# Column token order and host-made layouts in the dense stage of a hybrid encoder layer

**Trace summary.** How to read it: one execution, slowest core, us unless ns; L and a number is a source line. 1 busy time by engine, 2 the same in 40 slices (tenths; PEclk the granted TensorE clock), 3 DMA queues, 4 the chain that set the end, 5 groups by cost and what they waited for, 6 DMA issues and landing times.

```text
span 1311.9 us, 13711 instructions
## 1 busy us (share of the span) xinstructions
PE 1162.6 (89%) x5680; PEld 593.1 (45%) x5680; DVE 291.4 (22%) x472; ACT 196.1 (15%) x366; POOL 123.6 (9%) x60
## 2 busy tenths in 40 slices
PE   7999988998869989999979988997898899789874
PEld 6786876897743333334324322432332243234221
DVE  2014587745640020011002000200200020020005
ACT  4333434124100010010000001000000000010003
POOL 3412233511102100000000000000000000000003
PEclk9999999999769999999999999999999999999998
DMA  9513112047549999999999999999999999999992
GB/s 318 140 65 129 64 65 97 1 193 288 195 157 409 425 427 427 428 428 429 428 429 426 430 428 427 429 428 429 426 430 429 427 429 428 429 426 430 430 425 109
DMA packets 50908, 438.03 MB, mean 334 GB/s; under 512 B 6575, under 2 KB 11966, under 8 KB 25406
## 3 DMA queue, kind: packets, MB, share of 16 engines
q1 hardware_dynamic: 45760, 432.09, 79.0%
q10 hardware_dynamic: 5118, 5.52, 1.7%
HBM read 435.50 MB, written 2.11 MB: 334 GB/s over the span
## 4 chain that ended last, share of the span: by engine, by line
PE 71%; DMA 16%; DVE 6%; ACT 3%; issue 1%; POOL 1%; POOLq 0%; SPq 0%; DVEq 0%; ACTq 0%
PE bank L940 24%; DMA ring<-in_w_exp 16%; PE bank L962 16%; PE bank L899 5%; PE bank L972 4%; PE bank L663 3%; PE bank L668 3%; PE bank L665 3%; PE bank L652 2%; PE bank L644 1%; ACT yt L614 1%; PE bank L949 1%; PE bank L725 1%; PE bank L774 1%; PE bank L776 1%
## 5 line engine op out<-in xcount | busy, mean ns | idle before, releaser
L940 PE MATMUL bank<-ring,yt 128*64 128x512 f32 x2048 | 452.5, 595 | 43.3 <-DMA ring<-in_w_exp 43.3
L940 PEld LDWEIGHTS bank<-ring,yt 128*64 128x64 f32 x2048 | 142.9, 137 | 335.3 <-issue 256.3
L962 PE MATMUL bank<-ring,yt 128*64 128x512 f32 x992 | 221.0, 596 | 29.4 <-ACT yt L614 22.5
L962 PEld LDWEIGHTS bank<-ring,yt 128*64 128x64 f32 x992 | 72.2, 137 | 158.3 <-issue 121.4
L1229 DVE TENSOR_TENSOR work<-bank,work 128x512 f32<-128x512 f32 x32 | 22.1, 692 | 444.9 <-PE bank L940 444.9
L611 ACT ACTIVATE work<-bank 128x512 f32<-128x512 f32 x32 | 19.1, 597 | 550.9 <-PE bank L940 550.9
L379 POOL TENSOR_SCALAR stat<-stat 128x1 f32<-128x1 f32 x3 | 1.7, 554 | 867.1 <-ACT work L629 867.1
L1235 DVE TENSOR_TENSOR xT<-bank,xT 128x512 f32<-128x512 f32 x64 | 44.3, 692 | 165.3 <-PE bank L972 165.3
L899 PE MATMUL bank<-yt,res 128*128 128x128 f32 x512 | 63.7, 285 | 13.3 <-DVE yt L1215 13.3
L899 PEld LDWEIGHTS bank<-yt,res 128*128 128x128 f32 x512 | 60.7, 198 | 25.6 <-DVE xT L1235 17.7
L372 POOL TENSOR_TENSOR piece<-ring,piece 128x1024 fp32r<-128x1024 f32 x24 | 58.2, 2430 | 146.3 <-ACT piece L447 146.3
(11 more groups left out here) (147 smaller groups left out, 962.2 us busy)
## 6 DMA issues: line engine op xcount, KB each, us to landing
ring<-in_w_exp SPq DMA_DIRECT2D x182, 2048.0 KB, 30.2
ring<-in_w_exp SPq DMA_DIRECT2D x16, 1024.0 KB, 32.9
ring<-in_w_in SPq DMA_DIRECT2D x5, 2048.0 KB, 8.8
ring<-in_w_mix_out SPq DMA_DIRECT2D x2, 2048.0 KB, 7.6
res<-in_x SPq DMA_DIRECT2D x4, 512.0 KB, 5.2
ring<-in_w_in SPq DMA_DIRECT2D x4, 512.0 KB, 8.6
ring<-in_w_mem_k SPq DMA_DIRECT2D x1, 2048.0 KB, 8.9
ring<-in_w_mem_v SPq DMA_DIRECT2D x1, 2048.0 KB, 8.7
```

Source lines behind the costliest of these rows:

```text
L940: mm = nc.tensor.matmul(bank[2 * g + n % 2][64 * c:64 * c + 64, :], xeT[:, kk, 64 * e:64 * e + 64], exp_rhs(j, first, k, c), start=kk == 0 ...
L962: mm = nc.tensor.matmul(bank[5][64 * n:64 * n + 64, :], hidT[:, s, 64 * c:64 * c + 64], exp_rhs(j, first, s, n), start=(g, c, s) == (0, 0, ...
```

**Timings so far.**

| what | value |
|---|---|
| time, median of 3 runs | 1312.36 us (1312.35 to 1313.83) |
| time of the profiled execution | 1313.94 us |
| span in the profile | 1311.9 us |
| busy: TensorE matmul, weight load | 1162.6 us (89%), 593.1 us (45%) |
| busy: VectorE, ScalarE, GpSimd | 291.4 us (22%), 196.1 us (15%), 123.6 us (9%) |
| DMA | 438.03 MB, mean 334 GB/s |
| chain that ended last | TensorE 71%, DMA 16%, VectorE 6%, ScalarE 3% |

**Computes.**

```python
# D_MODEL 1024, SEQ 512 (a grid of 8 rows x 64 columns), 8 heads of 64, window 8 rows x 16 columns
proj = x @ w_in                                   # q, k, v, b_gate, c_gate, h, 512 columns each
scores = einsum('bhrqjk', q, k_rows) * Dh**-0.5 + bias(rpb)
scores = where(col_mask, scores, finfo.min)       # each query sees 16 columns of all 8 rows
y_na   = softmax(scores) @ v_rows
y_conv = b_gate * short_conv(c_gate * h, conv_w)  # 3 taps along the 512 tokens
x = LN1(alpha*x + concat(y_na, y_conv) @ w_mix_out)
x = LN2(alpha*x + cross_attention(x, mem))        # 4 heads of 128, 256 memory rows
x = LN3(alpha*x + expert_choice_moe(x))           # 16 experts, 64 tokens each
```

**Patch.** Tokens are ordered by column, then row, so a group of 16 columns is 128 consecutive tokens and a key chunk is a plain slice (the edge chunk two slices). The host reorders x, also hands it in transposed, and reorders the output back. mem comes in transposed; the dense weights come in contiguous chunks; bias and mask come as one 128 x 6144 table (3 MB). The transposes of x, mem and V fall away: x is split straight from SBUF, and V is projected with the tokens as the stationary side, four key chunks in four banks. A head's scores use its own 64 partitions of Q and K, the two heads of a unit in two banks. Bias, mask and maximum become one VectorE operation per head. The residual copy of x is loaded at the end of the attention. The convolution's taps reach 8 tokens away, with two small operations for the column ends.

```diff
+            def split_x(a):
+                k = slice(2 * a, 2 * a + 2)
+                act.wait_ge(x_in[a], 16)
+                nc.scalar.activation(x_hi[:, k, :], x_raw[:, k, :], ACT.Copy).then_inc(x_hi_act, 1)
+            split_x(0)
             split(0)
+            split_x(2)
             split(1)
-            load_small()
...
-                for j in range(2):
-                    h = slice(64 * j, 64 * j + 64)
-                    last = nc.scalar.activation(qz[h, 2 * n + j, :].rearrange("p (g r c) -> p g r c", g=4, r=ROWS),
-                                                pj[n % 2][h, :].rearrange("p (r g c) -> p g r c", r=ROWS, g=4),
-                                                ACT.Copy, scale=NAD ** -0.5)
-                last.then_inc(proj_kept[n % 2], 1)
-            load_bias()
+                nc.scalar.activation(qT[:, n, :], pj[n % 2][:, :], ACT.Copy, scale=NAD ** -0.5)\
+                    .then_inc(proj_kept[n % 2], 1)
+            load_small()
...
             for p in range(8):
                 from_x(p)
-            pe.wait_ge(mem_in, 16)
-            for t in range(MT):
-                for a in range(2):
-                    turn(TN_MEM + 2 * t + a, [(mem_tok[:, t, P * k:P * k + P], P, P) for k in range(4 * a, 4 * a + 4)])
-            for p in range(8, 12):
-                from_x(p)
-            for m in range(4):
-                pe.wait_ge(proj_kept[m % 2], (8 + m) // 2 + 1)
-                turn(TN_V + m, [(uT[:, m, P * a:P * a + P], P, P) for a in range(4)])
+            for p in V_PIECES:
+                v_from_x(p)
...
+                for j in range(2):
+                    for a in range(4):
+                        nc.tensor.matmul(px[a][:, :], key_x(0, k0 + j, a), hi[:, j, :], start=k0 + j == 0, stop=False)
+                        nc.tensor.matmul(px[a][:, :], key_x(1, k0 + j, a), hi[:, j, :], start=False, stop=False)
...
                 if u >= 2:
-                    pe.wait_ge(scores_kept[u % 2], u // 2)
-                for j in range(2):
-                    q = qz[:, 2 * hp + j, P * g:P * g + P]
-                    for a in range(2):
-                        mm = nc.tensor.matmul(ps[u % 2][:, M * j + P * a:M * j + P * a + P], q,
-                                              key_tokens(kT[:, hp, :], (g + a) % 4), start=True, stop=True)
+                    pe.wait_ge(maxed, u - 1)
+                for a in range(2):
+                    for j in range(2):
+                        h = slice(64 * j, 64 * j + 64)
+                        at = M * (u % 2) + P * a
+                        mm = nc.tensor.matmul(ps[j][:, at:at + P], qT[h, hp, P * g:P * g + P],
+                                              key_tokens(kT[h, hp, :], (g + a) % 4), start=True, stop=True)
...
-            nc.vector.memset(qz, 0.0).then_inc(zeroed, 1)
...
+            def low_x(a):
+                k = slice(2 * a, 2 * a + 2)
+                nc.vector.tensor_tensor(x_lo[:, k, :], x_raw[:, k, :], x_hi[:, k, :].bitcast(F32), ALU.subtract)\
+                    .then_inc(x_lo_kept, 1)
...
-                for a in range(2):
-                    last = nc.vector.tensor_tensor(by_chunk(flat, a), by_chunk(ps[b][:, :], a), window(u, a), ALU.add)
-                last.then_inc(scores_kept[b], 1)
-                dve.wait_ge(scores_kept[b], u // 2 + 1)
-                for a in range(2):
-                    last = nc.vector.tensor_tensor(by_chunk(flat, a), by_chunk(flat, a), col_mask(u, a), ALU.add)
-                link(last)
-                nc.vector.tensor_reduce(nmax[b], sc[b], AX, ALU.max, negate=True).then_inc(maxed, 1)
+                for j in range(2):
+                    last = nc.vector.tensor_tensor_reduce(sc[b][:, j, :], ps[j][:, M * b:M * b + M],
+                                                          bias[KIND[u % 4]][:, 2 * (u // 4) + j, :], -1.0, -FMIN, ALU.add,
+                                                          ALU.min, nmax[b][:, j:j + 1])
+                last.then_inc(maxed, 1)
```

More of the change, by code:

```diff
@@ L18 @@
 WIN_C = 16
-RPB_R, RPB_C = 15, 31
 MH = 4
@@ L32 @@
 CPP = 2 * CPE
[L33 to L39, removed]
+C_ID, C_TRI, C_ONE, C_RANK = 0, 128, 256, 384
+C_N = C_RANK + CAP
 def shape_constants():
@@ L53, in shape_constants @@
     c[:, C_RANK:C_RANK + CAP] = np.arange(1, CAP + 1)
[L54 to L58, removed]
-        for a in range(2):
-            key = cols[(g + a) % 4]
-            ok = (key[None, :] >= start[:, None]) & (key[None, :] < start[:, None] + WIN_C)
-            c[:, C_MASK + (2 * kind + a) * 16:][:, :16] = np.where(ok, 0, FMIN)
     return c
 KIND = (0, 1, 1, 2)
-BIAS_AT = ((8, 16), (0, 16), (0, 8))
-PJ_MK, PJ_MV, PJ_C, PJ_H, PJ_B, PJ_OUT, PJ_MQ, PJ_MO = 12, 16, 18, 22, 26, 30, 38, 46
-TN_MEM, TN_V, TN_NA, TN_X1, TN_MP, TN_X2, TN_AFF, TN_MASK = 0, 4, 8, 24, 32, 40, 48, 49
+PJ_MK, PJ_MV, PJ_C, PJ_H, PJ_B, PJ_OUT, PJ_MQ, PJ_MO = 8, 12, 14, 18, 22, 26, 34, 42
+TN_NA, TN_X1, TN_MP, TN_X2, TN_AFF, TN_MASK = 0, 16, 24, 32, 40, 41
 NU = 16
 MU = 8
-FILL = [[12, 13], [14, 15], [16], [17]] + [[n] for n in range(PJ_C, PJ_OUT)]
+FILL = [[PJ_MK, PJ_MK + 1], [PJ_MK + 2, PJ_MK + 3], [PJ_MV], [PJ_MV + 1]] + [[n] for n in range(PJ_C, PJ_OUT)]
 CH_MK, CH_MV, CH_OUT, CH_MQ, CH_MO = 3, 4, 8, 10, 11
@@ L86 @@
 PIECE_CHUNK = [c for c in (0, 1, 2, 5, 6, 7) for _ in range(4)]
-PIECE_PJ = list(range(12)) + list(range(PJ_C, PJ_OUT))
+V_PIECES = range(8, 12)
+PIECE_PJ = list(range(8)) + [None for _ in V_PIECES] + list(range(PJ_C, PJ_OUT))
 OUT_K = (4, 6, 0, 2)
@@ L98, with build @@
 MIX = 3 + 8
-def build(nc, x, mem, w_in, na_rpb, conv_w, w_mix_out, ln1_g, ln1_b, w_mem_q, w_mem_k, w_mem_v, w_mem_out,
+def build(nc, x, x_turned, mem_turned, dense, na_bias, conv_w, ln1_g, ln1_b,
           ln2_g, ln2_b, w_router, experts, ln3_g, ln3_b, consts, out):
@@ L143, in build @@
         uT = na[:, 10240:12288].rearrange("p (m t) -> p m t", m=4)
-        mem_tok = yt[:, 0:2048].rearrange("p (t d) -> p t d", t=MT)
-        rpb_win = ln[:, :, :].rearrange("p a d -> p (a d)").rearrange("p (h n) -> p h n", h=NAH)
+        x_raw = na[:, 4096:8192].rearrange("p (k t) -> p k t", k=KT)
+        bias_room = [res[:, :, :].rearrange("p t d -> p (t d)"), ln[:, :, :].rearrange("p a d -> p (a d)")]
+        bias = [bias_room[0][:, 2048 * n:2048 * n + 2048].rearrange("p (h n) -> p h n", h=NAH) for n in range(2)]
+        bias.append(bias_room[1].rearrange("p (h n) -> p h n", h=NAH))
+        edge_x = [parts(f"edge_x{n}", yt, 1024 * n, KT, P) for n in range(2)]
         taps_out = yt[:, 2048:4096].rearrange("p (m t) -> p m t", m=4)
@@ L224, in build @@
         scored = sem("scored")
-        scores_kept = [sem(f"scores_kept{b}") for b in range(2)]
         pv_done = sem("pv_done")
         att_kept = [sem(f"att_kept{b}") for b in range(2)]
-        zeroed, maxed, exped, probs_ready = (sem(n) for n in ("zeroed", "maxed", "exped", "probs_ready"))
+        maxed, exped, probs_ready = (sem(n) for n in ("maxed", "exped", "probs_ready"))
         var_ready, gained, rstd_ready, normed, scaled, shifted, summed = (
@@ L261, in raw_piece, with piece_used @@
         def raw_piece(p):
-            return pre_chunk(PIECE_CHUNK[p])[:, :, P * (p % 4):P * (p % 4) + P]
+            flat = pre_flat(PIECE_CHUNK[p])[:, 1024 * (p % 4):1024 * (p % 4) + 1024]
+            return flat.rearrange("p (k n) -> p k n", k=KT)
+        def piece_used(eng, p):
+            if p in V_PIECES:
+                eng.wait_ge(v_used, p - V_PIECES[0] + 1)
+            else:
+                eng.wait_ge(projected, PIECE_PJ[p] + 1)
         def exp_slot(j, first):
@@ L298, in load_pre @@
             def load_pre(c):
-                sp.dma_start(pre_chunk(c), pre_src[c]).then_inc(pre_in[PRE_SLOT[c]], 16)
+                sp.dma_start(pre_flat(c), dense[c]).then_inc(pre_in[PRE_SLOT[c]], 16)
             def load_exp(j, pair=0, first=True):
@@ L308, in load_exp, with load_x, load_q @@
                 sp.dma_start(exp_chunk(j, first), exp_src(pair, j)).then_inc(landed, 16)
-            sp.dma_start(cst[:, 0:C_TRI], consts[:, 0:C_TRI]).then_inc(ident_in, 16)
-            for t in range(TT):
-                sp.dma_start(res[:, t, :], x[0, P * t:P * t + P, :]).then_inc(x_in[t], 16)
-            for m in range(4):
-                sp.dma_start(raw_piece(m), pre_src[0][:, :, P * m:P * m + P]).then_inc(q_in[m], 16)
+            def load_x(a):
+                sp.dma_start(x_raw[:, 2 * a:2 * a + 2, :], x_turned[:, 2 * a:2 * a + 2, :]).then_inc(x_in[a], 16)
+            def load_q(m):
+                sp.dma_start(raw_piece(m), dense[0, :, 1024 * m:1024 * m + 1024].rearrange("p (k n) -> p k n", k=KT))\
+                    .then_inc(q_in[m], 16)
+            load_x(0)
+            load_q(0)
+            for a in range(1, 4):
+                load_x(a)
+            for m in range(1, 4):
+                load_q(m)
             load_pre(1)
@@ L419, in load_small @@
             def load_small():
[L420 to L426, removed]
```

(125 more changed lines are left out.)

99 lines of the change are left out of this document (40 added, 59 removed).

**Predicted.** TensorE was taken to bound the first 230 us almost everywhere, the DMA stream the experts behind. Gains of 5, 4, 7 and 1.5 us, with 0 for the start, summed to 17.5 us: 1295 us, 8 times in 10 between 1285 and 1303.

**After the run.** New time over old: 0.9934, so faster.

The kernel after takes 1304.11 us (median of 4 runs, 1302.29 to 1306.34) against 1312.53 us (4 runs, 1312.35 to 1313.83): a ratio of 0.9934, 95% interval 0.9922 to 0.9946, or 8.4 us faster. The forecast was 1295 us, and its range ended at 1303. The profiled execution of after is the fastest of its four runs, 1302.29 us with a span of 1300.5 us, so the two spans stand 11.4 us apart, 3 us more than the medians.

A forecast was written before the change was run, and what follows sets the result against it.

The forecast's parts named there:

- the transposes: Dense stage: transposes of mem (3.20 us stretch) and V (2.40 us) leave TensorE's path; counted 5 us gained.
- the scores: Attention: two heads side by side, at best half of 19.2 us; about ten TensorE-bound units gain, counted 4 us.
- VectorE's passes: Attention, 160 to 229 us: mask passes (1.2 us a unit) and separate maximum go; six or seven units gain, 7 us.
- the copies of Q: Q's projection: two of Q's copies become one; counted 1.5 us gained.
- the start: Before the first projection (12.6 us): sooner without transposes, but it waits for VectorE's chain; called doubtful, counted 0.
- perhaps beside GpSimd's subtracts: Start: VectorE's chain may run beside these; slowed by them, with unpaired scores and a slower new operation, 1317 us.
- whether the DMA had room for the 3 MB table: Dense stage: the 3 MB table comes while the DMA has room; no time was counted for it.
- a gain in the dense stage reaches the end in full: Experts: their DMA stream, share 1.00 at 424 GB/s, starts when the dense stage releases it, so savings carry through fully.

The follow-up runs named there:

- three other profiled kernels with the same start: The kernel after with small loads back in their old place (1311.42 us), bias and maximum in two VectorE steps (1306.32 us), or with a third pass too (1310.37 us).

**Why the prediction was right in direction and too large.**

The main cause of the gain, its largest part, is VectorE's shorter chain in the second half of the attention: from the end of the sixth mixer piece to the output projection the kernel takes 57.1 us instead of 63.6. With bias and maximum put back as two steps that stretch took 60.5 us, and with a third pass of the mask's shape 63.8 us, while the six mixer pieces ahead of it kept their 42.6 us. Passes over the scores that were hidden behind TensorE up to there cost time where VectorE also has the convolution's taps.

The forecast of 1295 us was a sum of 17.5 us; the profiled executions differ by 11.4 us and the medians by 8.4. Measured between the profiles, the terms are 5.9 us for the transposes, 2.4 for the scores, 5.8 for VectorE's passes, 0.2 for the copies of Q and 3.7 lost at the start; the other stretches give 0.8. Point by point:

- **The start was counted as 0 and cost 2.1 to 3.7 us. This is the step that failed.** The forecast saw that VectorE would now make part of x's high half and all of its low parts in one chain, "perhaps beside GpSimd's subtracts", and then gave it no price. The first projection ended at 22.06 us instead of 18.35 in the profiled execution, and at 20.4 to 20.5 in three other profiled kernels with the same start. With nothing changed but GpSimd's first subtract held back until x was split, it ended at 18.50 and the kernel took 1299.6 us, inside the forecast's range: a copy of 0.69 us had stretched to 2.17, and two subtracts of 2.35 to 4.53. In the kernel before, VectorE's operations at the start read one operand from PSUM, GpSimd began only when they were almost done, and each took 0.69 us. The 1.6 us between 20.5 and 22.06 are TensorE's pace in the third pass, 3.21 us instead of 2.0, and in the matmuls just ahead of it; no run shows what sets it.
- **The scores side by side were counted at 4 us and gave 2.4.** With the padded Q put back, units 0 to 3 took 0.8 us more, units 4 to 9 took 0.9 more and the rest 0.7 more. The forecast set out from half of the matmuls' 19.2 us of busy time in ten of the sixteen units, 6 us, and took 4; but that busy time contains ends that overlap with the next matmuls. From its own first weight load to the next piece's a unit's scores took 0.9 us of TensorE's time before and 0.64 after, with 0.12 to 0.17 us in which no weights load where the array changes from one shape to another.
- **VectorE's passes were counted at 7 us, and 6.5 came in that stretch, 0.7 of it by the scores side by side.** The forecast had six or seven units gain 1.2 us each. The chain of the kernel before has the passes in only four units, and 1.6 us came by a way that the forecast didn't have: TensorE had waited 2.05 us for VectorE there, its granted clock then fell to 0.50 (1.2 GHz) from 177 to 179 us, and the scores and the first pass behind the wait took 4.5 us instead of 2.9. In the kernel after the wait is 1.17 us and the clock stays at 1.00. So the mechanism held, and that the size nearly did is partly luck.
- **The transposes were counted at 5 us and gave 5.9** (3.3 around mem, 2.7 behind V, rounded), as the two stretches of the profile had suggested. No run put them back by themselves.
- **Q's copies were counted at 1.5 us, and 0.2 came.** The gap of 1.6 us between the second and third projection did go. But it was not the copies' alone. In the kernel before ScalarE issued the small loads from 13.0 to 23.1 us, so the first projection, done at 18.35, had its copies only from 24.14 on, and TensorE waited for them until 25.37. In the kernel after the same 10 us of issuing stand later, and a gap of 1.4 us came ahead of the seventh projection. The gap moved. The forecast looked only at whether the DMA had room for the 3 MB table and not at who issues it. With the loads put back where they stood before, TensorE stood still for 9.2 us, and the kernel took 1311.4 us.
- **That a gain in the dense stage reaches the end in full held**: behind the attention both kernels take the same time within 1 us, and the experts' stream keeps 424 GB/s.

The gap ahead of the third projection in the kernel before, with what ended it:

```profile
25.37 2.14 PE L663 MATMUL bank<-x_hi,piece 128*128 128x512 f32 x8 [1.60 <-ACT ring L473]
```

The 3 us between the medians' difference and the profiles' come from which executions were profiled: that of the kernel before lies 1.4 us above its median, that of the kernel after 1.8 us below. The four runs of the kernel after lie 4 us apart. A spread of that kind is seen at the start: of five profiled kernels that share these operations there, the first projection ended at 20.4 to 20.5 us in three and at 22.1 to 22.2 us in two. But the profiled execution of the kernel after has the late start and is still the fastest of its four, so where its spread lies is open.

**What to carry to other kernels.**

Moving work from PSUM operands to SBUF operands on VectorE puts it against GpSimd: before you call such a chain free, look whether a GpSimd operation stands beside it, and hold that one back if its result is needed later. When loads are moved, price the issuing engine's time, not only the bytes: a few small loads, here behind larger ones, can hold a queue for ten microseconds, which is free only while that engine has nothing to deliver. Fusing passes pays by stretch: of 28 us of saved VectorE time, what fell in units that TensorE limits gave nothing, and the stretch where VectorE came late became 6.5 us shorter, 1.6 of them because TensorE's granted clock no longer fell.

**What the runs showed of the hardware.**

The transposes that fell away had also kept TensorE busy from 5.0 us on. Without them the first matmuls stand apart by idle gaps, and a matmul of 512 columns took 0.5 to 0.6 us with its weights. The third pass of the first projection then ran at one pace or another from profile to profile. These two rows are the timelines of the kernel after and of the one with bias and maximum in two steps, the same code at that point:

```profile
18.85 3.21 PE L651 MATMUL bank<-x_hi,piece 128*128 128x512 f32 x8
```

```profile
18.40 2.01 PE L651 MATMUL bank<-x_hi,piece 128*128 128x512 f32 x8
```

Eight matmuls in 3.21 us against 2.01 is the pace of a pass at the clock's lower level: with the padded Q put back, eight took 3.04 us from 53.8 us on, where the granted clock was 0.50 (1.2 GHz) from 54 to 56. But here it reads 1.00 in both kernels, so a lower clock at the start is not shown.

In the attention the clock did fall. Behind a wait of 2.05 us in the kernel before, and of 1.86 and 2.66 us with bias and maximum in two and three steps, the granted clock came down to 0.50 for about 2 us; behind waits of 1.17 and 1.40 us in the kernel after it stayed at 1.00.

The Trainium skill, in "TensorEngine Tiling (Array Packing)", section "Key Properties", says that changing the tiling mode drains the array; the weight loads' idle times on either side of the paired scores, 0.17 us ahead and 0.12 us behind, agree with it.
